# Prompt attention taken head by head inside a unit, on one core of a Trainium2

## The chip, the cores and the metric

The kernel runs on one core of one Trainium2 chip, in one launch. The metric is device time in microseconds (us), the median of several runs. One further execution was recorded by the hardware profiler; its rows are what the prediction works with. PE is the matrix engine (PEld its weight loads), ACT the scalar engine, DVE the vector engine, POOL the GpSimd engine, SP the engine that issues most DMAs. Each engine has its own list of instructions; engines wait for each other on counting semaphores.

## What is computed

One layer of a hybrid decoder for a prompt of 1024 tokens and 64 sample tokens: a projection, three mixers (RWKV-7, a gated MLP, stick-breaking attention with 8 heads of 64), an output projection and a mixture of experts. Only the prompt's stick-breaking attention is touched. For one head and one query block:

```python
z = jnp.einsum('bqhd,bkhd->bhqk', q.astype(f32), k.astype(f32)) * (HEAD_DIM ** -0.5)
z = z + bias.astype(f32)[None, :, None, None]
mask = k_pos[None, :] < q_pos[:, None]
log_not = jnp.where(mask, jax.nn.log_sigmoid(-z), 0.0)
shifted = jnp.concatenate([log_not[..., 1:], jnp.zeros_like(log_not[..., :1])], axis=-1)
tail = lax.cumsum(shifted, axis=3, reverse=True)
A = jnp.where(mask, jnp.exp(jax.nn.log_sigmoid(z) + tail), 0.0)
return jnp.einsum('bhqk,bkhd->bqhd', A, v.astype(f32)).astype(q.dtype)
```

A weight is thus sigmoid(z) times the product of (1 - sigmoid(z)) over all later keys up to the query.

## The kernel before

`attention` (line 1592) works on a pair of heads at a time: 4 pairs, and in each the 8 query tiles of 128 tokens, from tile 7 down to tile 0. A pair and a tile make a **unit**, n = 0 to 31; `n % 8` is 0 for tile 7, which sees 1024 keys, and 7 for tile 0, which sees 128. Units of tiles 7 to 4 have two **chunks** (of scores) and two **parts** (of weights), since a PSUM bank holds 512 columns; units of tiles 3 to 0 have one of each.

For a unit, PE makes the scores of both heads (`scores`, L1727). ACT makes two sigmoids of each chunk and head (`odds`, L1810 for 1 - beta into `free`, L1811 for beta into `A`). POOL masks the diagonal block of both (`mask`, L1682, two selects a head). DVE multiplies 1 - beta up from the last key (`scan`, L1859) and beta by the result (`weigh`, L1864). PE turns the weights, one transpose for each block of 128 keys (`turn_weights`, L1742), into one of the two PSUM banks of `ps_a`. ACT evacuates a bank into SBUF (`keep_weights`, L1821). PE multiplies by the value rows (`values`, L1754).

The five engines run a software pipeline over **steps** n = 0 to 32, each written out in its engine's own order. In step n, PE makes the scores of unit n and turns and multiplies unit n - 1; ACT makes the sigmoids of unit n and evacuates the weights of unit n - 1. In the first three pairs PE also makes, in two halves a step (`fill(n, 0)`, `fill(n, 1)`, L1704), the query and key projection of the next pair; in a pair's steps 4 to 7 all of it lies in `fill(n, 0)`. In the last pair, steps 24 to 31, there is no such fill. PE's and ACT's orders before:

```python
for n in range(UNITS + 1):          # PE, L1771
    if n < UNITS:
        scores(n)
    fill(n, 0)
    if n:
        turn_weights(n - 1, 0)      # part 0 of both heads
        fill(n, 1)
        if parts_of(n - 1) == 2:
            turn_weights(n - 1, 1)  # part 1 of both heads
        values(n - 1, 0)
```

On ACT a step is `odds(n)`, all sigmoids of both heads, then `keep_weights(n - 1, c)` for each part, then what belongs to keys and projections (`keep_keys`, `keep_third`). On DVE a unit is scan, scan, weigh, weigh. A turn waits for its head's `weighed`, and for the evacuation two turns earlier (`bank_for`); an evacuation waits for its turn; `values` of a part waits for that part's evacuation of the second head. In steps 1 to 3 of a pair PE also turns key rows between the two `values`.

Of the kernel before, what the change touches and what calls it, by code (L numbers as in the profile page):

```python
# [17 lines left out]
ACT = mybir.ActivationFunctionType  # L18
AXX = mybir.AxisListType.X

P = 128
# [1570 lines left out]
def attention(nc, T, keep):  # L1592
# [4 lines left out]
    PAIRS, GROUP, WT = SH // 2, 4, 512  # L1597
# [5 lines left out]
    UNITS = PAIRS * NT  # L1603
    pair_of, tile_of = lambda n: n // NT, lambda n: TILES[n % NT]
# [2 lines left out]
              for lo in range(tile_of(n) // GROUP * WT, -1, -WT)]  # L1607
    first_chunk = [next(i for i, c in enumerate(chunks) if c[0] == n) for n in range(UNITS)]
    last_chunk = [max(i for i, c in enumerate(chunks) if c[0] == n) for n in range(UNITS)]
    parts_of = lambda n: tile_of(n) // GROUP + 1  # L1610
    values_before = [sum(parts_of(x_) for x_ in range(n)) for n in range(UNITS + 1)]

    turned_at, count = {}, 0
    for n in range(UNITS + 1):
        if n:
            for c in range(parts_of(n - 1)):
                for h in range(2):
                    turned_at[n - 1, c, h] = count
                    count += 1
        if n < UNITS and 1 <= n % NT <= K_ITEMS:  # L1620
            turned_at["key", pair_of(n), n % NT - 1] = count
            count += 1
    with Phase(nc, "at") as ph:
# [6 lines left out]
        qk, A = ph.sb("qk", [P, 2, 2, SEQ]), ph.sb("A", [P, 2, 2, SEQ])  # L1630
# [13 lines left out]
        with ph.block() as block:  # L1644
# [28 lines left out]
            @block.gpsimd  # L1673
            def _(pool):
                nc.gpsimd.tensor_copy(v_new[:, :], v_sb[0:NS, NT, :])

                def mask(n, h):

                    at = slice(tile_of(n) * P, tile_of(n) * P + P)
                    pool.wait_ge(g["z_read"], 2 * first_chunk[n] + h + 1)  # L1680
                    for t, fill in ((free[n % 2][:, h, at], 1.0), (A[:, n % 2, h, at], 0.0)):
                        last = nc.gpsimd.affine_select(out=t, in_=t, compare_op=ALU.is_gt, fill=fill, base=0, pattern=[[-1, P]],  # L1682
                                                       channel_multiplier=1)
                    last.then_inc(g["masked"], 1)

                for n in range(UNITS):
                    for h in range(2):
                        mask(n, h)

            @block.tensor  # L1690
            def _(pe):
# [26 lines left out]
                def scores(n):  # L1718
                    j, t = pair_of(n), tile_of(n)
                    if n % NT == 0:  # L1720
                        pe.wait_ge(g["qk_kept"], 8 * (j + 1))
                    for i in range(first_chunk[n], last_chunk[n] + 1):
                        _, lo, hi = chunks[i]
                        if i >= 2:
                            pe.wait_ge(g["z_read"], 2 * (i - 1))
                        for h, rows in enumerate(HALVES):
                            nc.tensor.matmul(ps_z[:, i % 2, h, 0:hi - lo], qk[rows, j % 2, 0, t * P:(t + 1) * P], qk[rows, j % 2, 1, lo:hi],  # L1727
                                             start=True, stop=True, skip_group_check=True).then_inc(g["z_done"], 1)
# [4 lines left out]
                        pe.wait_ge(g["at_kept"], item - 1)  # L1733
                    return ps_a[:, item % 2, :]

                def turn_weights(n, c):
                    for h in range(2):
                        pe.wait_ge(g["weighed"], 2 * n + h + 1)
                        ps = bank_for(turned_at[n, c, h])
                        for s_ in range(c * GROUP, min((c + 1) * GROUP, tile_of(n) + 1)):  # L1740
                            at = (s_ - c * GROUP) * P
                            last = nc.tensor.transpose(ps[:, at:at + P], A[:, n % 2, h, s_ * P:(s_ + 1) * P], ident[:, :])  # L1742
                        last.then_inc(g["turned"], 1)
# [27 lines left out]
                for n in range(UNITS + 1):  # L1771
# [3 lines that stand above are left out]
                    if n:  # L1775
                        turn_weights(n - 1, 0)
                        fill(n, 1)
                        if parts_of(n - 1) == 2:
                            turn_weights(n - 1, 1)
                        values(n - 1, 0)  # L1780
                    else:
                        fill(n, 1)
                    if n < UNITS and 1 <= n % NT <= K_ITEMS:
                        turn_keys(pair_of(n), n % NT - 1)
                    if n and parts_of(n - 1) == 2:
                        values(n - 1, 1)

            @block.scalar
            def _(act):
# [8 lines left out]
                    if c == 2:  # L1798
                        nc.scalar.activation((qs, ks)[x_][:, j, :], third(j, x_, c)[:, SEQ - lo:TOK - lo], ACT.Copy, scale=scale).then_inc(g["qk_kept"], 1)

                def odds(n):
                    if n >= 2:
                        act.wait_ge(g["turned"], turned_at[n - 2, parts_of(n - 2) - 1, 1] + 1)
                    for i in range(first_chunk[n], last_chunk[n] + 1):
                        _, lo, hi = chunks[i]
                        for h in range(2):
                            head = 2 * pair_of(n) + h
                            act.wait_ge(g["z_done"], 2 * i + h + 1)
                            z = ps_z[:, i % 2, h, 0:hi - lo]
                            nc.scalar.activation(free[n % 2][:, h, lo:hi], z, ACT.Sigmoid, bias=minus[:, head:head + 1], scale=-1.0)  # L1810
                            nc.scalar.activation(A[:, n % 2, h, lo:hi], z, ACT.Sigmoid, bias=bias[:, head:head + 1]).then_inc(g["z_read"], 1)  # L1811

                def keep_weights(n, c):
                    i = values_before[n] + c
                    if i >= 2:
                        act.wait_ge(g["av_done"], i - 1)
                    size = (min((c + 1) * GROUP, tile_of(n) + 1) - c * GROUP) * P
                    for h in range(2):
                        item = turned_at[n, c, h]
                        act.wait_ge(g["turned"], item + 1)  # L1820
                        nc.scalar.activation(a_T[:, i % 2 * 2 + h, 0:size], ps_a[:, item % 2, 0:size], ACT.Copy).then_inc(g["at_kept"], 1)  # L1821
# [13 lines left out]
                    for c in range(3):  # L1835
                        keep_third(0, x_, c)
                for n in range(UNITS + 1):
                    if n < UNITS:
                        odds(n)
                    if n:  # L1840
                        for c in range(parts_of(n - 1)):
                            keep_weights(n - 1, c)
                    if n < UNITS and 1 <= n % NT <= K_ITEMS:
                        keep_keys(pair_of(n), n % NT - 1)
                    if n < UNITS and pair_of(n) + 1 < PAIRS and n % NT in (0, 1, 2, 3, 5, 7):
                        i = n % NT if n % NT < 4 else (n % NT + 3) // 2
                        keep_third(pair_of(n) + 1, i // 3, i % 3)

            @block.vector
            def _(dve):  # L1850
                V = nc.vector
                dve.wait_ge(g["bias_loaded"], 16)
                V.tensor_scalar(minus[:, :], bias[:, :], -1.0, None, ALU.mult).then_inc(g["minus_done"], 1)

                def scan(n, h):
                    f = free[n % 2][:, h, 0:keys_of(n)]
                    dve.wait_ge(g["masked"], 2 * n + h + 1)
                    dve.wait_ge(g["z_read"], 2 * last_chunk[n] + h + 1)
                    V.tensor_tensor_scan(f[:, ::-1], f[:, ::-1], f[:, ::-1], 1.0, ALU.mult, ALU.min).then_inc(g["scanned"], 1)  # L1859

                def weigh(n, h):
                    to = keys_of(n) - 1
                    dve.wait_ge(g["scanned"], 2 * n + h + 1)
                    V.tensor_tensor(A[:, n % 2, h, 0:to], A[:, n % 2, h, 0:to], free[n % 2][:, h, 1:to + 1], ALU.mult).then_inc(g["weighed"], 1)  # L1864

                def keep_run(i):
                    n = (i + 1) * GROUP - 1
                    dve.wait_ge(g["av_done"], values_before[n + 1])
                    at = tile_of(n) * P
                    V.tensor_copy(mT[:, pair_of(n) + KT - SBW // P, at:at + WT], ps_o[:, :]).then_inc(g["run_kept"], 1)  # L1870

                for n in range(UNITS):
                    for h in range(2):
                        scan(n, h)
                    for h in range(2):
                        weigh(n, h)
                    if n and n % GROUP == 0:
                        keep_run(n // GROUP - 1)
                keep_run(UNITS // GROUP - 1)
# [1228 lines left out]
```

## Time and profile before

| what | value |
|---|---|
| median of 3 runs (lowest, highest) | 1493.68 us (1489.17, 1493.99) |
| the profiled execution's own time | 1495.65 us |
| its span, first to last instruction | 1493.9 us |
| busy share of the span, PE / DVE / ACT / POOL | 85% / 40% / 28% / 10% |
| mean granted clock of PE | 0.922 of full |
| the attention's steps: first scores to the last copy of its output | 224.8 to 470.9 us |
| of it the first three pairs, with fill | 224.8 to 411.1 us |
| of it the last pair, without fill | 411.1 to 470.9 us |

Times inside the span are us from its first instruction. "Busy" leaves out waiting. Shares over the span say little of one stage; the attention is 246 us of 1494.

### The profile page before, as it was taken

The page shows a single profiled execution, that of the slowest core. Times are in us where ns is not written, and L with a number is a line of the kernel's source. Part 1 is how long each engine was busy: PE and PEld are TensorE (multiplying, and loading weights), DVE is VectorE, ACT ScalarE, POOL GpSimd, SP SyncE. Part 2 cuts the span into 40 slices and gives each one's busy share as a digit, 9 for nine tenths or more (in the row PEclk, how much of TensorE's full clock was granted, in tenths as well). Part 3 has the DMA queues.
Part 4 walks back from the last instruction along what each step waited for, and adds up shares of the span by engine and source line. Part 5 has one row for each costly group of instructions (what it writes and reads, how often), then busy time and mean ns, then how long its engine had stood idle before and what let it go on. Part 6 is the DMA issues. An engine that isn't in the chain of part 4 may idle for free. (4 is left out here: it accounts for less than half of the span.)

```text
span 1493.9 us, 29123 instructions
## 1 busy us (share of the span) xinstructions
PE 1263.1 (85%) x10925; PEld 785.4 (53%) x10925; DVE 594.7 (40%) x1007; ACT 416.4 (28%) x850; POOL 142.7 (10%) x320
## 2 busy tenths in 40 slices
PE   5899999999976755899978999599944999999945
PEld 2554556565644544555457888444423555555521
DVE  3300515455465322246633566433353222222227
ACT  3101106566565433152021333112120111111113
POOL 0100102212111000200000000210000111110041
PEclk9899999999978877899998999799975999999978
DMA  9201203110001666505730000260104769856875
GB/s 361 97 0 41 67 15 127 44 30 15 16 1 53 228 204 225 186 28 197 242 131 17 4 4 4 90 177 29 42 22 182 266 220 312 306 166 243 298 259 185
DMA packets 92392, 191.76 MB, mean 128 GB/s; under 512 B 18523, under 2 KB 41570, under 8 KB 87043
## 3 DMA queue, kind: packets, MB, share of 16 engines
q1 hardware_dynamic: 78884, 158.09, 31.2%
q0 software_dynamic: 6256, 20.71, 4.2%
q10 hardware_dynamic: 7152, 11.55, 2.4%
q8 instruction: 72, 1.18, 0.3%
q14 instruction: 28, 0.23, 0.1%
HBM read 163.01 MB, written 27.31 MB: 127 GB/s over the span
## 5 line engine op out<-in xcount | busy, mean ns | idle before, releaser
L2656 PE MATMUL ex_ps_g<-all_mT,ex_xt 128*64 128x256 f32 x1344 | 157.1, 387 | 5.0 <-DMA all_mT<-in_exp_wu 3.6
L2266 PE MATMUL op_ps_o<-all_hT,op_m_t 128*128 128x512 f32 x256 | 116.1, 609 | 7.8 <-POOL op_m_t L2246 7.8
L2656 PEld LDWEIGHTS ex_ps_g<-all_mT,ex_xt 128*64 128x64 f32 x1344 | 94.0, 138 | 54.4 <-DMA all_mT<-in_exp_wu 5.4
L583 PE MATMUL rp_ps<-all_hT,kv_rp_w 128*128 128x384 f32 (+1 forms) x336 | 107.0, 473 | 0.8 <-PEq L1930 0.8
L352 PE MATMUL fr_big<-all_mT,all_hT 128*128 128x256 f32 (+3 forms) x288 | 95.8, 497 | 3.0 <-DVE all_hT L405 3.0
L1704 PE MATMUL at_ps_p<-all_hT,mix_at_w 128*128 128x363 f32 (+1 forms) x288 | 96.0, 476 | 0.0
L1859 DVE TENSOR_TENSOR_SCAN mix_v_g<-mix_v_g 128x1024 f32<-128x1024 f32 (+3 forms) x32 | 46.9, 1485 | 104.0 <-ACT at_A L1811 80.0
L583 PEld LDWEIGHTS rp_ps<-all_hT,kv_rp_w 128*128 128x128 f32 x336 | 62.5, 190 | 46.4 <-issue 10.9
L2266 PEld LDWEIGHTS op_ps_o<-all_hT,op_m_t 128*128 128x128 f32 x256 | 48.7, 194 | 66.3 <-issue 58.1
L2675 PE MATMUL ex_ps_y<-all_hT,ex_hid_T 128*64 128x512 f32 x336 | 80.4, 599 | 2.8 <-issue 1.6
L352 PEld LDWEIGHTS fr_big<-all_mT,all_hT 128*128 128x128 f32 (+1 forms) x288 | 54.7, 191 | 43.6 <-issue 38.2
L1704 PEld LDWEIGHTS at_ps_p<-all_hT,mix_at_w 128*128 128x128 f32 x288 | 51.8, 189 | 39.5 <-issue 14.0
L2852 DVE COPY ex_hid<-ex_ps_g 64x256 f32<-64x256 f32 x42 | 18.0, 428 | 131.8 <-PE ex_ps_g L2656 131.8
L2712 ACT ACTIVATE ex_hid<-ex_ps_g 64x256 f32<-64x256 f32 x42 | 15.9, 378 | 162.6 <-PE ex_ps_g L2656 162.6
L1754 PE MATMUL at_ps_o<-rwkv_R,mix_v_sb 128*64 128x128 f32 x576 | 45.1, 298 | 15.1 <-ACT rwkv_R L1821 15.1
L1811 ACT ACTIVATE at_A<-at_ps_z,at_bias 128x512 f32<-128x512 f32 (+3 forms) x96 | 57.0, 593 | 0.0
L1821 ACT ACTIVATE rwkv_R<-at_ps_a 128x512 f32<-128x512 f32 (+3 forms) x96 | 43.3, 501 | 38.5 <-PE at_ps_a L1742 37.5
L1859 DVE TENSOR_TENSOR_SCAN rwkv_g<-rwkv_g 128x896 f32<-128x896 f32 (+3 forms) x32 | 38.8, 1229 | 36.9 <-ACT at_A L1811 18.6
L1742 PE MATMUL at_ps_a<-all_ident,at_A 128*128 128x128 f32 x288 | 44.1, 288 | 10.5 <-ACT rwkv_R L1821 9.1
L2075 ACT ACTIVATE sa_kt<-sa_ps_t 128x512 f32<-128x512 f32 x64 | 37.1, 597 | 57.0 <-PE sa_ps_t L1999 56.2
L1742 PEld LDWEIGHTS at_ps_a<-all_ident,at_A 128*128 128x128 f32 x288 | 35.2, 147 | 29.1 <-issue 20.9
L2717 ACT ACTIVATE ex_y<-ex_ps_y 128x512 f32<-128x512 f32 x42 | 25.1, 598 | 87.4 <-PE ex_ps_y L2675 87.4
(466 smaller groups left out, 2069.6 us busy)
## 6 DMA issues: line engine op xcount, KB each, us to landing
all_mT<-in_exp_wg SPq DMA_DIRECT2D x34, 512.0 KB, 6.1
all_mT<-in_exp_wu SPq DMA_DIRECT2D x34, 512.0 KB, 7.4
all_hT<-in_exp_wd SPq DMA_DIRECT2D x17, 1024.0 KB, 7.6
sa_v<-in_cache_v SPq DMA_DIRECT2D x64, 256.0 KB, 4.0
rp_w_mod<-in_w_mod SPq DMA_DIRECT2D x16, 1024.0 KB, 4.9
slot_rows<-ex_y ACTq DMA_DIRECT2D x84, 128.0 KB, 5.8
rwkv_R<-in_cache_k SPq DMA_DIRECT2D x32, 256.0 KB, 3.9
rwkv_B<-in_cache_k SPq DMA_DIRECT2D x32, 256.0 KB, 4.2
```

The lines of the kernel that those rows point to most:

```text
L352: last = nc.tensor.matmul(big[0:m, n % 2, col:col + hi - lo], hT[:, k, n * P:n * P + m], wv[:, k, lo:hi], start=(k == 0), stop=(k == KT - 1))
L583: last = nc.tensor.matmul(ps[:, i % SLOTS, 0:hi - lo], w[:, n % 2, k, :], hT[:, k, lo:hi], start=(k == 0), stop=(k == KT - 1))
L1704: last = nc.tensor.matmul(third(j, x_, c), w[:, x_, k, :], hT[:, k, lo:hi], start=(k == 0), stop=(k == KT - 1), skip_group_check=True)
L1742: last = nc.tensor.transpose(ps[:, at:at + P], A[:, n % 2, h, s_ * P:(s_ + 1) * P], ident[:, :])
L1754: last = nc.tensor.matmul(ps_o[rows, t % GROUP * P:t % GROUP * P + P], v_sb[:, s_, col:col + HD], a_T[:, i % 2 * 2 + h, at:at + P], start= ...
L1811: nc.scalar.activation(A[:, n % 2, h, lo:hi], z, ACT.Sigmoid, bias=bias[:, head:head + 1]).then_inc(g["z_read"], 1)
L1821: nc.scalar.activation(a_T[:, i % 2 * 2 + h, 0:size], ps_a[:, item % 2, 0:size], ACT.Copy).then_inc(g["at_kept"], 1)
L1859: V.tensor_tensor_scan(f[:, ::-1], f[:, ::-1], f[:, ::-1], 1.0, ALU.mult, ALU.min).then_inc(g["scanned"], 1)
L2075: nc.scalar.activation(kt[:, half, :, at:at + P], ps_t[:, n % 2, :].rearrange("p (f s) -> p f s", f=FT), ACT.Copy).then_inc(g["kt_kept"], 1)
L2266: last = nc.tensor.matmul(ps_o[0:m, u, lo:lo + 512], m_t[:, u, k, 0:m], w[:, k, lo:lo + 512], start=(k == 0), stop=(k == KT - 1))
L2656: final = nc.tensor.matmul(ps_g[rows, u, 0:DE], xt[:, k, HALVES[u]], w1[:, u, x_, k, :], start=(k == 0), stop=(k == KT - 1))
L2675: final = nc.tensor.matmul(ps_y[rows, u, :], hid_T[:, k, :], wd[:, u, k, x_ * (D // 2):(x_ + 1) * (D // 2)], start=(k == 0), stop=(k == FK ...
```

## The change

It takes each head of a unit through its steps before the other. On ACT a step becomes: sigmoids of head 0 of unit n, evacuations of head 0 of unit n - 1, sigmoids of head 1, evacuations of head 1. On DVE a unit becomes scan, weigh, scan, weigh. On PE the turns of a unit go by head (both parts of head 0, then `fill(n, 1)`, then both parts of head 1) instead of by part, and `values` of both parts come after. The order of the scores, the number and size of all instructions, and all buffers stay. The semaphore counts follow (`read_at`, `turned_at`).

```diff
+    read_at, count = {}, 0
+    for n in range(UNITS):
+        for h in range(2):
+            for i in range(first_chunk[n], last_chunk[n] + 1):
+                count += 1
+                read_at[i, h] = count
...
-            for c in range(parts_of(n - 1)):
-                for h in range(2):
+            for h in range(2):
+                for c in range(parts_of(n - 1)):
                     turned_at[n - 1, c, h] = count
...
-                            pe.wait_ge(g["z_read"], 2 * (i - 1))
+                            pe.wait_ge(g["z_read"], max(read_at[i - 2, h] for h in range(2)))
...
-                def turn_weights(n, c):
-                    for h in range(2):
-                        pe.wait_ge(g["weighed"], 2 * n + h + 1)
+                def turn_weights(n, h):
+                    pe.wait_ge(g["weighed"], 2 * n + h + 1)
+                    for c in range(parts_of(n)):
                         ps = bank_for(turned_at[n, c, h])
...
                         turn_weights(n - 1, 0)
                         fill(n, 1)
-                        if parts_of(n - 1) == 2:
-                            turn_weights(n - 1, 1)
+                        turn_weights(n - 1, 1)
                         values(n - 1, 0)
...
-                    if n < UNITS:
-                        odds(n)
-                    if n:
-                        for c in range(parts_of(n - 1)):
-                            keep_weights(n - 1, c)
+                    for h in range(2):
+                        if n < UNITS:
+                            odds(n, h)
+                        if n:
+                            keep_weights(n - 1, h)
...
                     for h in range(2):
                         scan(n, h)
-                    for h in range(2):
                         weigh(n, h)
```

`odds(n, h)` and `keep_weights(n, h)` are the old functions with the head as the outer loop; the masks wait for `read_at` of their own head.

**ACT, step 5 of the first pair** (unit 5 has 384 keys, unit 4 has 512; `rwkv_R` is the evacuated weights, `at_ps_p` a projection). Before:

```order
L1810 ACTIVATE rwkv_g<-at_ps_z,at_minus 128x384
L1811 ACTIVATE at_A<-at_ps_z,at_bias 128x384
L1810 ACTIVATE rwkv_g<-at_ps_z,at_minus 128x384
L1811 ACTIVATE at_A<-at_ps_z,at_bias 128x384
L1821 ACTIVATE rwkv_R<-at_ps_a 128x512 x2
L1797 ACTIVATE at_qk<-at_ps_p 128x363
```

Of the change:

```order
L1814 ACTIVATE rwkv_g<-at_ps_z,at_minus 128x384
L1815 ACTIVATE at_A<-at_ps_z,at_bias 128x384
L1825 ACTIVATE rwkv_R<-at_ps_a 128x512
L1814 ACTIVATE rwkv_g<-at_ps_z,at_minus 128x384
L1815 ACTIVATE at_A<-at_ps_z,at_bias 128x384
L1825 ACTIVATE rwkv_R<-at_ps_a 128x512
L1802 ACTIVATE at_qk<-at_ps_p 128x363
```

Two sigmoids of the second head now stand between the two evacuations, behind the first one's wait for PE.

**PE, step 2 of the first pair** (unit 1 has 896 keys, so 7 blocks a head). Before:

```order
L1704 MATMUL at_ps_p<-all_hT,mix_at_w 128x362 x4
L1742 MATMUL at_ps_a<-all_ident,at_A 128x128 x8
L1704 MATMUL at_ps_p<-all_hT,mix_at_w 128x362 x4
L1742 MATMUL at_ps_a<-all_ident,at_A 128x128 x6
L1754 MATMUL at_ps_o<-rwkv_R,mix_v_sb 64x128 x8
```

Of the change:

```order
L1710 MATMUL at_ps_p<-all_hT,mix_at_w 128x362 x4
L1748 MATMUL at_ps_a<-all_ident,at_A 128x128 x7
L1710 MATMUL at_ps_p<-all_hT,mix_at_w 128x362 x4
L1748 MATMUL at_ps_a<-all_ident,at_A 128x128 x7
L1760 MATMUL at_ps_o<-rwkv_R,mix_v_sb 64x128 x8
```

Before, the 8 turns ahead of the second fill were part 0 of both heads, which the first `values` needs; now they are all of head 0, and head 1, which `values` needs as well, is turned right before it.

## Rows read from the trace of the kernel before

**Rows 1.** Stretches: us; PE, PEld, DVE, ACT, POOL busy (instructions); clock, DMA share, GB/s
```profile
260.00:280.00 20.00, 18.61 (x127) 11.94 (x126) 8.87 (x13) 10.38 (x23) 4.43 (x12) 1.00 0.20 55
...
420.00:440.00 20.00, 16.19 (x110) 11.40 (x110) 14.39 (x12) 12.83 (x25) 4.18 (x8) 0.70 0.00 0
```

**Rows 2.** PE's wait for evacuations, three pairs with fill: total us, times, longest
```profile
PE at_ps_o L1754 <- ACT rwkv_R L1821: 6.2, 9, 0.8
```

**Rows 3.** PE's waits in the last pair, without fill
```profile
PE at_ps_o L1754 <- ACT rwkv_R L1821: 8.9, 5, 4.0
PE at_ps_a L1742 <- ACT rwkv_R L1821: 7.3, 4, 2.7
PE at_ps_a L1742 <- DVE at_A L1864: 1.1, 2, 0.8
```

**Rows 4.** Timeline, step 5: start, us, engine, line, [idle before <- releaser]
```profile
271.63 0.57 ACT L1811 ACTIVATE at_A<-at_ps_z,at_bias 128x384 f32<-128x384 f32 x1
272.09 0.58 ACT L1810 ACTIVATE rwkv_g<-at_ps_z,at_minus 128x384 f32<-128x384 f32 x1
...
273.54 1.03 PE L1742 MATMUL at_ps_a<-all_ident,at_A 128*128 128x128 f32 x8
...
274.23 1.09 ACT L1821 ACTIVATE rwkv_R<-at_ps_a 128x512 f32<-128x512 f32 x2 [1.09 <-PE at_ps_a L1742]
...
275.37 1.09 PE L1754 MATMUL at_ps_o<-rwkv_R,mix_v_sb 128*64 128x128 f32 x16 [0.80 <-ACT rwkv_R L1821]
```

**Rows 5.** Timeline, sigmoids of 256 keys (step 6) and of 128 (step 7)
```profile
277.56 0.47 ACT L1811 ACTIVATE at_A<-at_ps_z,at_bias 128x256 f32<-128x256 f32 x1
277.92 0.47 ACT L1810 ACTIVATE mix_v_g<-at_ps_z,at_minus 128x256 f32<-128x256 f32 x1
...
282.73 0.36 ACT L1811 ACTIVATE at_A<-at_ps_z,at_bias 128x128 f32<-128x128 f32 x1
282.98 0.37 ACT L1810 ACTIVATE rwkv_g<-at_ps_z,at_minus 128x128 f32<-128x128 f32 x1
```

**Rows 6.** Timeline, step 4: sigmoids of 512 keys, the turns, the values
```profile
264.94 0.68 ACT L1811 ACTIVATE at_A<-at_ps_z,at_bias 128x512 f32<-128x512 f32 x1
265.51 0.69 ACT L1810 ACTIVATE mix_v_g<-at_ps_z,at_minus 128x512 f32<-128x512 f32 x1
...
266.75 1.03 PE L1742 MATMUL at_ps_a<-all_ident,at_A 128*128 128x128 f32 x8
...
268.90 1.31 PE L1754 MATMUL at_ps_o<-rwkv_R,mix_v_sb 128*64 128x128 f32 x20
```

**Rows 7.** Timeline, step 1: the turns of part 1, the values
```profile
239.52 1.03 PE L1742 MATMUL at_ps_a<-all_ident,at_A 128*128 128x128 f32 x8
...
240.48 1.09 PE L1754 MATMUL at_ps_o<-rwkv_R,mix_v_sb 128*64 128x128 f32 x16
```

**Rows 8.** Timeline, step 8 (after a pair's last unit): second fill, then values
```profile
291.30 2.60 PE L1704 MATMUL at_ps_p<-all_hT,mix_at_w 128*128 128x363 f32 x8
...
293.83 0.44 PE L1754 MATMUL at_ps_o<-rwkv_R,mix_v_sb 128*64 128x128 f32 x4
```

**Rows 9.** Timeline, step 26 (last pair): first sigmoid, first evacuations, values
```profile
430.58 0.47 ACT L1810 ACTIVATE mix_v_g<-at_ps_z,at_minus 128x256 f32<-128x256 f32 x1 [1.05 <-PE at_ps_z L1727]
...
434.30 1.14 ACT L1821 ACTIVATE rwkv_R<-at_ps_a 128x512 f32<-128x512 f32 x2
...
436.39 1.98 PE L1754 MATMUL at_ps_o<-rwkv_R,mix_v_sb 128*64 128x128 f32 x16
```

**Rows 10.** PE's busy time and clock, 2 us each, in step 26
```profile
432.00:434.00 2.00, 0.37 (x4) 1.00 0.00 0
...
436.00:438.00 2.00, 2.00 (x19) 0.50 0.00 0
```

**Rows 11.** Timeline, step 1: a DVE scan and a POOL select
```profile
236.44 4.25 DVE L1859 TENSOR_TENSOR_SCAN rwkv_g<-rwkv_g 128x896 f32<-128x896 f32 x2
...
236.64 2.00 POOL L1682 TENSOR_SCALAR_AFFINE_SELECT at_A<-at_A 128x128 f32<-128x128 f32 x1
```

More of the change, by code:

```diff
@@ L1679, in mask @@
                     at = slice(tile_of(n) * P, tile_of(n) * P + P)
-                    pool.wait_ge(g["z_read"], 2 * first_chunk[n] + h + 1)
+                    pool.wait_ge(g["z_read"], read_at[first_chunk[n], h])
                     for t, fill in ((free[n % 2][:, h, at], 1.0), (A[:, n % 2, h, at], 0.0)):
@@ L1799, in keep_third, with odds, keep_weights @@
                         nc.scalar.activation((qs, ks)[x_][:, j, :], third(j, x_, c)[:, SEQ - lo:TOK - lo], ACT.Copy, scale=scale).then_inc(g["qk_kept"], 1)
-                def odds(n):
+                def odds(n, h):
+                    head = 2 * pair_of(n) + h
                     if n >= 2:
-                        act.wait_ge(g["turned"], turned_at[n - 2, parts_of(n - 2) - 1, 1] + 1)
+                        act.wait_ge(g["turned"], turned_at[n - 2, parts_of(n - 2) - 1, h] + 1)
                     for i in range(first_chunk[n], last_chunk[n] + 1):
                         _, lo, hi = chunks[i]
-                        for h in range(2):
[L1807 to L1818, printed above, removed]
+                        act.wait_ge(g["z_done"], 2 * i + h + 1)
+                        z = ps_z[:, i % 2, h, 0:hi - lo]
+                        nc.scalar.activation(free[n % 2][:, h, lo:hi], z, ACT.Sigmoid, bias=minus[:, head:head + 1], scale=-1.0)
+                        nc.scalar.activation(A[:, n % 2, h, lo:hi], z, ACT.Sigmoid, bias=bias[:, head:head + 1]).then_inc(g["z_read"], 1)
+                def keep_weights(n, h):
+                    for c in range(parts_of(n)):
+                        i = values_before[n] + c
+                        if i >= 2:
+                            act.wait_ge(g["av_done"], i - 1)
+                        size = (min((c + 1) * GROUP, tile_of(n) + 1) - c * GROUP) * P
                         item = turned_at[n, c, h]
@@ L1857, in scan @@
                     dve.wait_ge(g["masked"], 2 * n + h + 1)
-                    dve.wait_ge(g["z_read"], 2 * last_chunk[n] + h + 1)
+                    dve.wait_ge(g["z_read"], read_at[last_chunk[n], h])
                     V.tensor_tensor_scan(f[:, ::-1], f[:, ::-1], f[:, ::-1], 1.0, ALU.mult, ALU.min).then_inc(g["scanned"], 1)
@@ L1874, in _ @@
                         scan(n, h)
-                    for h in range(2):
                         weigh(n, h)
```

## The prediction

> **What bounds the kernel now.** I read the stretches first, then PE's waits, then the timeline of single steps. In a stretch with fill PE is busy 18.61 of 20 us at clock 1.00, ACT 10.38, DVE 8.87 [rows 1]: in the three pairs with fill PE sets the pace, and a microsecond that PE waits there is a microsecond of the kernel. PE's wait there is for the evacuation ahead of `values`, 6.2 us in 9 pieces of at most 0.8 [rows 2]: 9 pieces in three pairs is three a pair, and step 5 shows one, 0.80 us [rows 4]. In the last pair, without fill, PE waits far more, 8.9 us before `values` and 7.3 before turns, both for evacuations, and 1.1 for DVE's weights [rows 3], and the clock falls (0.70, [rows 1]). There a chain sets the pace: scores, sigmoids, evacuations, values, next scores. After the attention the program runs on in phases, so I let what the attention loses or gains go through to the end.
>
> **DVE and POOL.** Scan, weigh, scan, weigh makes the first head's weights ready earlier, by one scan (4.25 / 2 = 2.1 us for 896 keys, [rows 11]), and each weigh now follows the scan that it needs. What that back-to-back wait costs no row here shows: at least nothing (it cannot gain), at most, I say, one evacuation's 0.55 us [rows 4], 64 times. DVE has 11 idle us in 20 with fill and 5.6 without [rows 1], and the turns come some microseconds later, so I price it at nothing; without that cover it would be a part of the POOL rival below. The second head's sigmoids, masks and scan come later; with fill, 2.6 us of projection [rows 8] lie ahead of the next turn and hide it.
>
> **The queue that matters is ACT's.** Head 0's evacuation waits for PE's turn, and PE's turn for the fill before it. In the old order all sigmoids of the step were done by then. In the new one the second head's sigmoids stand behind that wait, and the second head's evacuation, for which `values` waits on PE, behind these sigmoids. Queued behind the waiting `values` on PE are the next scores and fill, everything.
>
> **Steps 5, 6, 7 of a pair (one part, no fill between the turns).** Step 5 now: turns start at 273.54, the first evacuation at 273.54 + 0.69, the second right after it, `values` at 275.37 [rows 4]. Between the two evacuations now stand two sigmoids of 384 keys, one every 272.09 - 271.63 = 0.46 us: +0.92. In step 6 they are of 256 keys, 0.36 apart, in step 7 of 128, 0.25 apart [rows 5]: +0.72 and +0.50. Sum 2.1 us a pair.
>
> **Step 4 (two parts, no fill between the turns).** Before, `values` began 268.90 - 266.75 = 2.15 us after the first turn [rows 6]. Now: 0.69 to the first evacuation; 0.55 for 512 columns [rows 4]; part 1 of head 0, one block, some 0.25 (the spacing of two 128-column sigmoids, [rows 5]); two sigmoids of 512 keys, 0.57 each [rows 6]; part 0 of head 1, 0.60 with its landing (1.09 - 0.55 + 0.05, [rows 4]). That is 3.23, +1.1 us a pair.
>
> **Steps 1 to 3 (two parts, fill between the turns).** ACT does the second head's sigmoids during the second fill (2.6 us, [rows 8], against four sigmoids of at most 0.57 = 2.3), so they cost nothing. But `values` needs the bank that was turned last but one. From the second head's first turn: 0.69 to the evacuation and 0.60 for it, 1.29 us, while PE has only the head's own turns to do, 240.48 - 239.52 = 0.96 for 8 blocks [rows 7], 0.12 a block, so 0.84 for 7 and 0.72 for 6. Waits of 0.33, 0.45 and 0.57 where there were none: +1.35 us a pair. Little hides it; if four sigmoids ran longer than the fill, it would be more.
>
> **Step 0 of the second and third pair.** Before, `values` followed the second fill at once (291.30 + 2.60 against 293.83, [rows 8]). Now the second head's one block is turned after the fill and evacuated: 0.69 less three blocks' 0.36, plus 0.25, is 0.58, less the 0.12 of the turn itself: +0.5, twice.
>
> **The last pair.** Step 26 before: first sigmoid 430.58, `values` 436.39 [rows 9], with ACT waiting between part 0 and part 1 for turns whose bank it had only just emptied. Now ACT runs through: two sigmoids of 256 and two of 512 (1.86), two evacuations (0.57 and some 0.47), again 1.86, one evacuation with landing 0.60 = 5.36, so 435.94: -0.45. Step 25 I take to gain as much, step 27, with a shorter part 1, nothing; steps 28 to 31 have their ACT chain as long as before, since sigmoids and evacuations there already follow each other without a gap in either order; the end of step 32, turn, evacuate, turn, evacuate, loses some 0.3. Together -0.6. The bounds are wide: the gain cannot be more than all waits for banks and weights, 7.3 + 1.1 = 8.4 us [rows 3]; a loss, by a late second head, is bounded by the rival on POOL.
>
> **The sum.** 3 x (2.1 + 1.1 + 1.35) = 13.7; + 1.0; - 0.6: +14.1 us. PE's clock may add to it: the new gaps, up to 0.80 + 0.92 = 1.7 us in step 5, are shorter than what preceded the fall in step 26, where PE was busy 0.37 of 2 us and ran at 0.50 shortly after [rows 10]. From nothing to the price of the clock rival, I take the near end and add 0.9: +15. The profiled execution's own 1495.65 us becomes 1510.7; it lies 2.0 above the median of the runs, 1493.68, so I predict 1508.7 us, 1% slower.
>
> **The rivals.**
> *Faster: ACT's waits vanish and nothing takes their place.* The place is PE's turning waits of the last pair, 8.4 us [rows 3], with ACT's sigmoids put into ACT's own idle time. It decides if the second head's evacuation starts as soon as its turn is done, in steps 4 to 7 too. Then 1493.7 - 8.4 = 1485.3. For it: ACT is busy only half of the time [rows 1]. Against: in steps 4 to 7 ACT's idle time lies ahead of the first turn, where the new order may no longer use it for head 1. Chance 5%.
> *No change that shows.* The delays run into waits that PE has anyway, 6.2 us [rows 2], so that about a third of the 14.1 stays, less what the last pair gains: within 4 us, 1490 to 1498. Against: the waits I counted begin where the old ones end. Chance 10%.
> *The clock falls in the filled pairs.* A mean clock of 0.70 over 20 us [rows 1] is 12 us at half rate, 6 us lost, over two steps: 3 a step. With fill, where less is idle, I estimate half of that in steps 4 and 5 of three pairs: 6 x 1.5 = 9 us, 1518 with the 15; in half of them 1513. For it: gaps double in steps 4 to 7. Chance 15%.
> *The masks come late.* A POOL select that began at 236.64 took 2.00 us and ended 0.1 us after the scan that began at 236.44 [rows 11]: it was held while DVE worked. The new order puts a weigh right behind each first scan, so the second head's two selects may sit behind both, then its scan, then its weigh, then its turn. With fill, 2.6 us of projection hide it; in steps 28 to 31 nothing does, and each could lose one weigh, half a scan, some 1 us: 4 us, 1512.7. Chance 5%. The Trainium skill (SBUF — State Buffer, "Who interferes with whom") says that a DVE instruction with two SBUF inputs contends with a GpSimd instruction that reads SBUF, and that one fully blocks the other; by that rule the selects would lose whole DVE instructions, as in this rival, and the select of 2.00 us agrees with it.
>
> **How the numbers follow.** My case, 1503 to 1513, has 65%. A measurement of this kernel can tell some 0.3%, 4.5 us, from no change. Slower by more than that: 65 + 15 + 5 = 85%; within it 10%; faster 5%. The range leaves out the faster case, most of no change and the worst of the clock: 1499 to 1518.
>
> **What would show it.** Right: in the filled pairs PE's wait before `values` grows from 6.2 to some 20 us, over 21 to 24 places, longest about 1.7; the waits before turns in the last pair shrink from 7.3; the attention's steps take 260 us in place of 246, the rest as before; second-head sigmoids stand in the timeline right behind a first-head evacuation. Wrong: if PE's wait before `values` in steps 4 to 7 stays at 0.8 (ACT not held), if turns wait for DVE by over 3 us in sum (masks), or if the clock leaves 1.00 between 240 and 420 us.

## Result and the profile after

| | before | after |
|---|---|---|
| median of 4 runs each | 1491.43 us | 1508.21 us |
| lowest, highest | 1486.1, 1493.99 | 1500.75, 1514.57 |
| ratio, 95% interval | | 1.0119 (1.0087 to 1.0150) |
| span of the profiled execution | 1493.9 us | 1508.5 us |

The change makes the kernel 17 us slower, 1.2%. On the page, PE and ACT do the same work to a us: PE 1263.1 us busy before and 1262.3 after, ACT 416.4 and 416.0. DVE is busy 8.3 us longer (594.7 and 603.0), and in the filled pairs (the three with fill) PE waits for it nowhere. What was added to PE's time is waiting.

PE's waits of the changed kernel in the three filled pairs (engine, line, for whom: total us, times, longest) answer to [rows 2]. L1760 is `values`, L1748 the turns:

```profile
PE at_ps_o L1760 <- ACT rwkv_R L1825: 20.5, 23, 1.7
PE at_ps_a L1748 <- ACT rwkv_R L1825: 2.2, 3, 0.7
```

The same view of its last pair answers to [rows 3]:

```profile
PE at_ps_o L1760 <- ACT rwkv_R L1825: 14.8, 9, 4.0
PE at_ps_a L1748 <- ACT rwkv_R L1825: 3.9, 4, 1.3
PE at_ps_a L1748 <- DVE at_A L1868: 0.4, 1, 0.4
```

In the filled pairs the wait before `values` went from 6.2 us in 9 pieces to 20.5 in 23. In the last pair it moved: 8.9 + 7.3 + 1.1 = 17.3 us before, 14.8 + 3.9 + 0.4 = 19.1 now, less before the turns and more before `values`.

The timeline of step 5 of the changed kernel (start, us, engine, line, [idle before <- releaser]) answers to [rows 4]:

```profile
275.81 1.03 PE L1748 MATMUL at_ps_a<-all_ident,at_A 128*128 128x128 f32 x8
...
276.50 0.60 ACT L1825 ACTIVATE rwkv_R<-at_ps_a 128x512 f32<-128x512 f32 x1 [2.08 <-PE at_ps_a L1748]
276.99 0.57 ACT L1814 ACTIVATE rwkv_g<-at_ps_z,at_minus 128x384 f32<-128x384 f32 x1
277.46 0.58 ACT L1815 ACTIVATE at_A<-at_ps_z,at_bias 128x384 f32<-128x384 f32 x1
277.92 0.61 ACT L1825 ACTIVATE rwkv_R<-at_ps_a 128x512 f32<-128x512 f32 x1
...
278.58 1.09 PE L1760 MATMUL at_ps_o<-rwkv_R,mix_v_sb 128*64 128x128 f32 x16 [1.74 <-ACT rwkv_R L1825]
```

ACT stood idle 2.08 us for the first head's turn with the second head's two sigmoids behind it; they run between the evacuations, and PE waits 1.74 us where it waited 0.80.

In step 4 of the same view PE waits twice, for a bank between the heads' turns and ahead of `values`. It answers to [rows 6]:

```profile
266.42 0.71 PE L1748 MATMUL at_ps_a<-all_ident,at_A 128*128 128x128 f32 x5
...
267.86 0.74 PE L1748 MATMUL at_ps_a<-all_ident,at_A 128*128 128x128 f32 x5 [0.73 <-ACT rwkv_R L1825]
...
269.58 2.11 PE L1760 MATMUL at_ps_o<-rwkv_R,mix_v_sb 128*64 128x128 f32 x20 [0.98 <-ACT rwkv_R L1825]
```

How long a pair lasts is read from the start of its first unit's scores to the next pair's (the last pair's end is the end of the last copy to `mT`; the first pair is counted from the scores of step 1, 7.0 us after its first scores in each profile). The rows of the kernel before:

```profile
231.79 1.77 PE L1727 MATMUL at_ps_z<-at_qk 64*128 64x384 f32 x8
...
286.62 1.99 PE L1727 MATMUL at_ps_z<-at_qk 64*128 64x512 f32 x8
...
348.87 1.99 PE L1727 MATMUL at_ps_z<-at_qk 64*128 64x512 f32 x8
...
411.12 1.99 PE L1727 MATMUL at_ps_z<-at_qk 64*128 64x512 f32 x8
...
470.16 0.69 DVE L1870 COPY all_mT<-at_ps_o 128x512 f32<-128x512 f32 x1 [1.52 <-PE at_ps_o L1754]
```

The rows of the changed kernel:

```profile
230.21 1.77 PE L1733 MATMUL at_ps_z<-at_qk 64*128 64x384 f32 x8
...
292.72 1.99 PE L1733 MATMUL at_ps_z<-at_qk 64*128 64x512 f32 x8
...
360.13 1.99 PE L1733 MATMUL at_ps_z<-at_qk 64*128 64x512 f32 x8
...
429.32 1.99 PE L1733 MATMUL at_ps_z<-at_qk 64*128 64x512 f32 x8
...
489.16 0.69 DVE L1874 COPY all_mT<-at_ps_o 128x512 f32<-128x512 f32 x1 [1.55 <-PE at_ps_o L1760]
```

| us | pair 1 | pair 2 | pair 3 | last pair | sum |
|---|---|---|---|---|---|
| before | 54.83 | 62.25 | 62.25 | 59.73 | 239.06 |
| after | 62.51 | 67.41 | 69.19 | 60.53 | 259.64 |
| after, second profile (below) | 59.27 | 67.41 | 67.54 | 59.10 | 253.32 |

The attention lost 20.6 us in the first profile; the span grew by 14.6. The rest, 6.0, lies outside: the scores of step 1 began 1.6 us earlier than before, and what follows the attention took 1018.7 us in place of 1023.1. The second profile of the same kernel has 1022.8 there, so that part is the scatter of executions. From the first scores to the last copy the attention took 266.6 us in the first profile and 260.3 in the second, against 246.1 before.

### The profile page after: what moved, and what is told of

Its sections match the earlier page's. It is cut to its first block and busy times, and to the rows that moved or that the text cites. A ratio compares the mean times of both kernels' runs of the same rounds, so it can differ in the third digit from the quotient of the medians.

```text
span 1508.5 us, 29168 instructions
## 1 busy us (share of the span) xinstructions
PE 1262.3 (84%) x10925; PEld 784.2 (52%) x10925; DVE 603.0 (40%) x1007; ACT 416.0 (28%) x850; POOL 142.3 (9%) x320
## 5 line engine op out<-in xcount | busy, mean ns | idle before, releaser
L1710 PE MATMUL at_ps_p<-all_hT,mix_at_w 128*128 128x363 f32 (+1 forms) x288 | 99.2, 489 | 0.0
L1760 PE MATMUL at_ps_o<-rwkv_R,mix_v_sb 128*64 128x128 f32 x576 | 46.0, 303 | 35.3 <-ACT rwkv_R L1825 35.3
L1760 PEld LDWEIGHTS at_ps_o<-rwkv_R,mix_v_sb 128*64 128x64 f32 x576 | 34.1, 148 | 45.3 <-ACT rwkv_R L1825 43.3
L1748 PE MATMUL at_ps_a<-all_ident,at_A 128*128 128x128 f32 x288 | 41.8, 280 | 6.5 <-ACT rwkv_R L1825 6.1
```

The source lines that it names most:

```text
L1710: last = nc.tensor.matmul(third(j, x_, c), w[:, x_, k, :], hT[:, k, lo:hi], start=(k == 0), stop=(k == KT - 1), skip_group_check=True)
L1760: last = nc.tensor.matmul(ps_o[rows, t % GROUP * P:t % GROUP * P + P], v_sb[:, s_, col:col + HD], a_T[:, i % 2 * 2 + h, at:at + P], start= ...
```

## Experiments

**The changed kernel again**, unedited.

> The changed kernel once more, unedited, for what repeats and what doesn't. If the added time is the order of ACT's queue, PE's wait before values in the three filled pairs is again 19 to 20 us in 22 pieces, longest 1.7, and a filled pair without a fall of the clock lasts 67.4 us. If the clock is what varies, the pairs with a fall are others or fewer, each some 2 us longer than 67.4. A cause outside the attention would show as a stage before or after it that moves by over 3 us in the same direction again.

Measured: 1511.19 us, ratio 1.0155 (1.0107 to 1.0202). In the filled pairs PE again waits 20.5 us in 23 pieces before `values`, and each single wait is the one of the first profile to 0.01 us. The clock is what varies: in the first profile there are stretches in the filled pairs in which the granted clock is 0.50 of full (a fall). The timeline of steps 5 and 6 in the first profile, the scores and the half projection:

```profile
271.62 1.65 PE L1733 MATMUL at_ps_z<-at_qk 64*128 64x384 f32 x4
...
280.25 4.33 PE L1710 MATMUL at_ps_p<-all_hT,mix_at_w 128*128 128x362 f32 x8
```

The same view of this run, the same scores and step 5's `values`:

```profile
270.63 0.92 PE L1733 MATMUL at_ps_z<-at_qk 64*128 64x384 f32 x4
...
276.81 1.09 PE L1760 MATMUL at_ps_o<-rwkv_R,mix_v_sb 128*64 128x128 f32 x16 [1.74 <-ACT rwkv_R L1825]
```

And the view by stretches, 270 to 290 us (us; PE, PEld, DVE, ACT, POOL busy; clock, DMA share, GB/s), the first profile and then this run:

```profile
270.00:290.00 20.00, 16.83 (x95) 10.75 (x91) 8.20 (x13) 6.51 (x15) 2.73 (x10) 0.83 0.00 0
```

```profile
270.00:290.00 20.00, 15.73 (x108) 10.18 (x106) 8.78 (x15) 8.11 (x21) 3.28 (x12) 1.00 0.07 19
```

The first has 0.83, and its scores take 1.65 us against 0.92; the second has 1.00. The falls cost the first 62.51 - 59.27 = 3.2 us in pair 1 and 69.19 - 67.54 = 1.7 in pair 3.

**No interleaving on ACT**: the changed kernel with all sigmoids of a step ahead of its evacuations.

```diff
-                    for h in range(2):
-                        if n < UNITS:
-                            odds(n, h)
-                        if n:
-                            keep_weights(n - 1, h)
+                    if n < UNITS:
+                        for h in range(2):
+                            odds(n, h)
+                    if n:
+                        for h in range(2):
+                            keep_weights(n - 1, h)
```

> The changed kernel with one thing undone: on ACT all sigmoids of a step (head 0, head 1) come before all its evacuations (head 0, head 1); turns and DVE stay by head. Theory (second-head sigmoids between the evacuations cost steps 4 to 7, the turn order costs steps 0 to 3): the waits before values of steps 5 to 7 go back to 0.8, 0.7 and 0.6 us, those of steps 1 to 3 stay at 0.3, 0.4, 0.5; a filled pair lasts 64 to 64.5 us, no fall of the clock, the time is 5 to 7 us above before (ratio 1.004). Rival (the order of the turns on PE is the whole cost): a filled pair stays at 67 us, the time 15 us above. Rival (DVE and POOL by head are the cost): the same, 15 us above, and turns wait for DVE.

Measured: pairs 2 and 3 at 64.88 us, waits of 0.80, 0.69 and 0.59 in steps 5 to 7 as before the change, and 0.31, 0.42, 0.53 in steps 1 to 3 as after it. Steps 4 and 5 of this kernel:

```profile
267.86 0.71 PE L1748 MATMUL at_ps_a<-all_ident,at_A 128*128 128x128 f32 x5
...
270.68 1.31 PE L1760 MATMUL at_ps_o<-rwkv_R,mix_v_sb 128*64 128x128 f32 x20 [0.64 <-ACT rwkv_R L1825]
...
277.15 1.09 PE L1760 MATMUL at_ps_o<-rwkv_R,mix_v_sb 128*64 128x128 f32 x16 [0.80 <-ACT rwkv_R L1825]
```

So of the 5.16 us that pair 2 lost, 67.41 - 64.88 = 2.53 is the interleaving and 64.88 - 62.25 = 2.63 what is left without it, which I put down to the order of the turns (it was not run alone). Not all of the 2.63 lies in steps 0 to 3, as the theory had it. In step 4 `values` still comes 270.68 - 267.86 = 2.82 us after the first turn, against 2.15 before the change and 3.16 with it: there the turn order costs 0.67 and the interleaving only 0.34. The total was missed: ratio 1.0087 (1.0056 to 1.0119), 13 us, where 5 to 7 were expected. What was missed is the last pair, which I had not worked out for this order: it takes 65.43 us against 59.73. There PE waits 11.0 us for banks and 9.6 before `values`:

```profile
PE at_ps_a L1748 <- ACT rwkv_R L1825: 11.0, 4, 2.9
PE at_ps_o L1760 <- ACT rwkv_R L1825: 9.6, 7, 4.0
```

Turning by head fills both banks with head 0, and head 1 then waits until ACT has done all sigmoids. These waits are 20.6 us, 3.3 more than before; PE's own work takes 2.6 longer (43.95 us busy against 41.37) at a mean clock of 0.76 against 0.82.

**DVE's order alone**, in the kernel before.

```diff
                     for h in range(2):
                         scan(n, h)
-                    for h in range(2):
                         weigh(n, h)
```

> The kernel before with DVE's order alone changed: scan, weigh, scan, weigh. Theory: DVE has cover, nothing moves: the filled pairs stay at 62.25 us, the last pair at 59.7 within 0.5, the time within 0.3% of before. Rival (the weigh right behind its scan, or the masks held by it, cost something on the path): PE's waits for DVE's weights appear in the filled pairs and the time is 3 to 7 us above.

Measured: ratio 0.9997 (0.9972 to 1.0023), pair 2 at 62.26, the last pair at 59.23. No wait of PE for DVE appears in the filled pairs, here or in the changed kernel. The zero in the sum stands.

**The half projection between the turns in steps 4 to 7**, in the changed kernel and, the same line, in the kernel before.

```diff
-                    if i < 4 or part == 0:
+                    if i < 4 or part == 1:
```

> The changed kernel, but in steps 4 to 7 of a pair the projection's half stands between the turns of the two heads instead of ahead of both, as it does in steps 0 to 3. Theory: ACT does the second head's sigmoids beside that half, so what is left before values is one turn and one evacuation, 0.6 to 0.9 us a step instead of 1.7 (step 4, with its bank), 1.74, 1.42, 1.11; a filled pair lasts some 64.3 us in place of 67.4, no fall of the clock, the time is 5 to 7 us above before. Rival (masks and scans by head are late): with the cover ahead of the turns gone, turns wait for DVE by over 1 us a step and the pair stays at 66 us or more.

> The kernel before, with the same move of the projection's half in steps 4 to 7: behind the turns, ahead of values. Theory: both evacuations run beside it, PE's waits before values (6.2 us in the filled pairs) and the bank waits of step 4 (1.8) go, a filled pair lasts 59.6 us in place of 62.25, the time is 8 us below before (ratio 0.995). Rival: turns come before DVE has the weights, PE waits for DVE instead, some 0.7 us a step, and the time stays within 2 us of before.

Measured with the change: waits of 0.64, 0.75, 0.64 and 0.53 in steps 4 to 7, pair 2 at 63.62 us, ratio 1.0020 (0.9999 to 1.0041), a smaller loss than the 5 to 7 us expected. Moving 2.6 us of PE work takes 3.8 us off pair 2, with ACT's order as in the changed kernel. No turn in the filled pairs waits for DVE. Step 5, the second head's evacuation and `values`:

```profile
271.83 0.60 ACT L1825 ACTIVATE rwkv_R<-at_ps_a 128x512 f32<-128x512 f32 x1 [0.99 <-PE at_ps_a L1748]
...
272.48 1.09 PE L1760 MATMUL at_ps_o<-rwkv_R,mix_v_sb 128*64 128x128 f32 x16 [0.75 <-ACT rwkv_R L1825]
```

ACT has done the second head's sigmoids and stands idle 0.99 us for PE's turn: the sigmoids between the evacuations cost nothing where PE has work beside them.

Measured without the change: pair 2 at 59.16 us, the waits in the filled pairs gone (what is left is at the very start), ratio 0.9953 (0.9937 to 0.9969), 1482.08 us. The timeline of step 5 of this kernel, with no wait ahead of `values`:

```profile
270.50 2.61 PE L1704 MATMUL at_ps_p<-all_hT,mix_at_w 128*128 128x363 f32 x8
...
271.60 1.10 ACT L1821 ACTIVATE rwkv_R<-at_ps_a 128x512 f32<-128x512 f32 x2
...
273.04 1.09 PE L1754 MATMUL at_ps_o<-rwkv_R,mix_v_sb 128*64 128x128 f32 x16
```

And all of PE's waits in its filled pairs:

```profile
PE at_ps_z L1727 <- ACT kv_ks L1799: 0.6, 1, 0.6
```

The move thus gains 3.1 us a pair in the old order too. With the half at the same place the two orders are still 63.62 - 59.16 = 4.5 us a pair apart: head by head, `values` now waits in all of steps 1 to 7 for the last head's turn and evacuation.

**Scores ahead of values**, on top of that line, in the old order and head by head: PE makes the next unit's scores and turns the keys while it would wait for evacuations (a pair's first scores stay where they were, they need the last projection).

```diff
+                scores(0)
                 for n in range(UNITS + 1):
-                    if n < UNITS:
-                        scores(n)
                     fill(n, 0)
...
-                        values(n - 1, 0)
                     else:
                         fill(n, 1)
+                    if n + 1 < UNITS and not (pair_of(n) + 1 < PAIRS and n % NT == NT - 1):
+                        scores(n + 1)
                     if n < UNITS and 1 <= n % NT <= K_ITEMS:
                         turn_keys(pair_of(n), n % NT - 1)
+                    if n:
+                        values(n - 1, 0)
                     if n and parts_of(n - 1) == 2:
                         values(n - 1, 1)
+                    if pair_of(n) + 1 < PAIRS and n % NT == NT - 1:
+                        scores(n + 1)
```

> The kernel before with the half projection of steps 4 to 7 behind the turns, and with the next unit's scores (except the first of a pair) and the key turns ahead of values. Theory (in the last pair PE stands at values for evacuations, and ACT then for scores behind values): scores run in PE's wait and ACT gets them earlier; the last pair falls from 59.7 us to about 50, filled pairs stay at 59.2, the time is 15 to 18 us below before (ratio 0.989). Rival (ACT's own chain of sigmoids and evacuations already bounds the last pair): the last pair stays at 57 us or more and the time at 8 to 10 us below.

> The changed kernel, head by head, with the same two moves on PE. Theory (head by head costs only because values waits uncovered for the second head's evacuation): the scores cover most of that wait, filled pairs come to 59.2 to 60.5 us, and the kernel is within 5 us of the one in the old order with the same moves. Rival (head by head costs something else, DVE, POOL or ACT itself): filled pairs stay at 62 us or more, or turns wait for DVE, and it is 10 us or more slower than that one.

| | pair 2 | pair 3 | last pair | median | ratio to before, 95% |
|---|---|---|---|---|---|
| old order | 58.48 | 58.47 | 51.41 | 1473.36 | 0.9883 (0.9841 to 0.9926) |
| head by head | 59.44 | 59.44 | 45.28 | 1469.34 | 0.9856 (0.9817 to 0.9895) |

Both beat the kernel before, and head by head is not behind any more: it is 1 us longer in a filled pair and 6 shorter in the last. The two intervals overlap, so which one is faster as a whole stays open. PE's waits in the last pair, old order first (the kernel before had 7.3 us for banks and 8.9 before `values`, [rows 3]), head by head second:

```profile
PE at_ps_a L1742 <- ACT rwkv_R L1825: 4.9, 4, 2.2
PE at_ps_z L1727 <- ACT at_A L1815: 2.7, 2, 1.4
PE at_ps_a L1742 <- DVE at_A L1868: 2.4, 2, 1.9
PE at_ps_o L1754 <- ACT rwkv_R L1825: 1.4, 4, 0.6
```

```profile
PE at_ps_a L1748 <- DVE at_A L1872: 3.5, 6, 1.2
PE at_ps_z L1733 <- ACT at_A L1819: 3.2, 2, 2.7
PE at_ps_o L1760 <- ACT rwkv_R L1829: 1.8, 4, 0.6
PE at_ps_a L1748 <- ACT rwkv_R L1829: 1.3, 2, 0.7
PE at_ps_a L1767 <- ACT rwkv_R L1829: 0.4, 1, 0.4
```

With `values` covered, the bank wait is what the old order keeps (4.9 against 1.3). That ACT's interleaving shortens it head by head is seen in the changed kernel, 3.9 us with it and 11.0 without; with the scores ahead it was not undone. But all waits together are 11.4 us in the old order and 10.2 head by head, so they are only about 1 of the 6 us. The rest is PE's own work, which runs at a mean clock of 0.83 in the old order and 0.96 head by head. The stretch of the last pair in the old order (us; PE, PEld, DVE, ACT, POOL busy; clock, DMA share, GB/s; the one head by head stands at the end of this document):

```profile
397.00:448.00 51.00, 38.82 (x279) 24.12 (x277) 33.77 (x35) 35.57 (x77) 14.38 (x32) 0.83 0.04 12
```

PE is busy 38.82 us there and 34.20 head by head. Why the clock stays up in the one and not in the other, no run here shows.

## Why the prediction was right

1508.7 us were predicted, 1508.21 measured. As a difference, +15 was predicted; the four runs of each kernel give +16.8, and the second four runs, beside their own runs of the kernel before, +21.5 (16 to 30 by the interval), so the forecast lies at the low end of what was measured. Step by step, predicted and measured added wait of one step (measured from the waits ahead of `values` in the second or third pair, less those of before; step 4 from the first turn to `values`, 269.58 - 266.42 = 3.16 us less 2.15):

| step of a pair | 0 | 1 | 2 | 3 | 4 | 5 | 6 | 7 |
|---|---|---|---|---|---|---|---|---|
| predicted, us | 0.5 | 0.33 | 0.45 | 0.57 | 1.1 | 0.92 | 0.72 | 0.50 |
| measured, us | 0.43 to 0.55 | 0.31 | 0.42 | 0.53 | 1.01 | 0.94 | 0.73 | 0.52 |

- *The queue that matters is ACT's.* Right, and shown: undoing the interleaving alone takes the waits of steps 5 to 7 back to 0.80, 0.69 and 0.59; covering it with PE work takes step 5 to 0.75.
- *The turn order in steps 0 to 3.* Right: the waits of 0.31, 0.42 and 0.53 stay when ACT's interleaving is undone.
- *Step 4.* Right in size, 1.01 for 1.1, and wrong in what it is made of, so here the sum was lucky. By the prediction's sum the two sigmoids are all of it: 3.23 us less their 1.14 is 2.09, no more than the 2.15 before, so nothing is left for the turn order. Without the interleaving 0.67 of it stays: by head, PE stands 0.73 us for a bank before it can turn the second head, and ACT must wait for that turn in any case.
- *DVE at nothing.* Right, by the run that changes DVE alone.
- *The last pair, -0.6.* -0.63 in the profile without falls in the filled pairs, +0.80 in the other, within its bounds. The chain worked out for step 26 came out: from the first sigmoid to `values` it takes 448.89 - 443.53 = 5.36 us in the second profile, as predicted, against 5.81 before.

```profile
443.53 0.47 ACT L1814 ACTIVATE mix_v_g<-at_ps_z,at_minus 128x256 f32<-128x256 f32 x1 [1.08 <-PE at_ps_z L1733]
...
448.89 1.98 PE L1760 MATMUL at_ps_o<-rwkv_R,mix_v_sb 128*64 128x128 f32 x16 [1.71 <-ACT rwkv_R L1825]
```

Step 25 gained 0.27 us, not as much as step 26. PE's waits as a whole did not shrink: the bank waits fell from 7.3 to 3.9, but the wait before `values` grew by 5.9, since `values` needs the third of four evacuations, where it needed the second. And the mean clock over the last pair was 0.85 in the profile with -0.63 and 0.82 in the other two, so that the total agrees is partly luck.

- *The clock, +0.9.* The step that did not hold. The prediction took the near end because its new gaps, up to 1.7 us, are shorter than what preceded the fall in step 26, and named a clock that leaves 1.00 between 240 and 420 us as a sign of being wrong. In the first profile that sign came: the falls cost 4.9 us (3.2 and 1.7), and the first of them came in step 4, after waits of 0.73 and 0.98 us, ahead of any gap of 1.7. In the second profile there was none. As a mean of the two it would be 2.5; two profiles are too few to say what a usual execution has. The rival with falls in the filled pairs thus happened, in one profile of two, at about half of its price of 9.
- *The rivals that fell.* Faster: the turning waits of the last pair did not vanish, they moved. No change: the delays began where the old waits ended, as the table shows. Late masks: in the last pair PE waited 0.4 us for DVE, less than the 1.1 before.

The sum of the terms, 14.1 us without the clock, is matched by the second profile: 253.32 - 239.06 = 14.3. That the total came within 0.5 us is luck, since medians of the same kernel here were 1508.21 and 1511.19, and the base it was added to, 1493.68, is 2 to 4 us above the later medians of the kernel before (1491.43 and 1489.73).

## What to carry to other kernels

In an engine's own list, an instruction that waits holds everything behind it (here two sigmoids behind ACT's 2.08 us in step 5): before two streams are interleaved there, ask what will stand behind each wait and who on the bounding engine waits for that. The interleaving cost its own length where the bounding engine had nothing of its own to do in the meantime (0.94 us in step 5), less where the queue would have had to wait anyway (0.34 in step 4), and nothing beside 2.6 us of PE work, so look for work that can be moved into that place; here one changed condition gave back 3.8 us a pair, and in the old order it gained 3.1. The same order can lose in one surrounding and be no worse in another: test a reorder again once the wait that made it costly is covered.

## What was not expected of the hardware

- With the same program and, in the filled pairs, waits equal to 0.01 us, PE's clock fell to its lower level (1.2 of 2.4 GHz) in two filled pairs of one execution and in none of another (the mean over 270 to 290 us is 0.83 and 1.00). The longest gap, 1.74 us in step 5, occurs three times in either, so in this kernel a gap of that size goes with a fall or without one. The first fall came before any such gap, and the other execution passes the same place without one. Stretches on both sides of it (us; PE busy; clock, DMA share, GB/s), first profile, then the second:

```profile
267.00:270.00 3.00, 1.29 (x15) 0.99 0.10 28
270.00:273.00 3.00, 3.00 (x22) 0.50 0.00 0
```

```profile
267.00:270.00 3.00, 1.34 (x17) 1.00 0.07 20
270.00:273.00 3.00, 3.00 (x23) 1.00 0.00 0
```

- In the last pair of the kernel by head with scores ahead, POOL is busy 23.38 us with the same 32 selects that took 11.93 us before, and turns wait 3.5 us for DVE in 6 places. The selects that take longer, the rival of the prediction that did not decide, are there in the slower kernels by head too: 14.77 us in the first profile of the changed kernel, where PE waits 0.4 us for DVE, and 19.07 without the interleaving, where it waits for DVE nowhere. Longer waits for DVE came with the scores ahead, and in the old order as well: 2.4 us with POOL at 14.38, where the kernel before waited 1.1. The stretches of the last pair (us; PE, PEld, DVE, ACT, POOL busy; clock, DMA share, GB/s), before and then this kernel:

```profile
411.00:471.00 60.00, 41.49 (x283) 26.49 (x279) 33.80 (x35) 35.57 (x77) 11.93 (x32) 0.82 0.04 10
```

```profile
402.00:447.00 45.00, 34.20 (x282) 20.74 (x279) 35.23 (x35) 34.99 (x77) 23.38 (x32) 0.96 0.05 13
```

The Trainium skill (SBUF — State Buffer, "Who interferes with whom") has a DVE instruction with two SBUF inputs and a GpSimd instruction that reads SBUF block each other; the longer selects agree with it. No run here takes that contention away, so that it lengthens the selects is argued, not shown, and so is any part that it has in the 3.5 us.
